# Where VectorE does its expert rows around each attention head: one chunk ahead of a head's finish instead of two chunks around it

## The chip, the cores and the metric

The kernel runs on one core of one Trainium2 chip. The metric is the device time of one execution, in microseconds (us); lower is better. TensorE is called PE here, VectorE DVE, ScalarE ACT, GpSimd POOL; SP starts the plain DMAs. PE's clock has two levels, 1.2 and 2.4 GHz; the profile gives the granted share, 0.50 or 1.00, or a mean between them.

## The reference

One inference step of a two-layer model on five blocks of 128 tokens: one block of context, four of latent tokens. Each layer has an attention part and a PEER part (a mixture of 16384 single-vector experts):

```python
x = layer_norm(ALPHA * x + g1 * merge_groups(outs, ...), ...)      # outs: gMLP, three attention groups
x = layer_norm(ALPHA * x + g2 * peer_ffn(x * (1 + sc2) + sh2, p), ...)
...
# peer_ffn, for each token: 8 heads x 16 experts picked by two top-16 searches
act = gelu(einsum('thkd,td->thk', peer_u[eid], xb))
out = einsum('thk,thkd->td', gate * act, peer_v[eid])
...
# attention: 12 heads in three groups of 4 (B neighbourhood, C latent, D sliding window)
pr = softmax(q @ k.T * scale + bias);  out = pr @ v
```

All of it is in float32. The vectors `peer_u[eid]` and `peer_v[eid]` are 4 KB each and differ for every token, so for a block of 128 tokens each of the 8 x 16 choices is a gather of 512 KB from `peer_u` and one from `peer_v`: 256 gathers for a block.

## The kernel before

The kernel is a list of steps, with a barrier after each. `step_input` projects a block, `step_attend_route(L, b, ...)` does the attention of block `b` in layer `L`, the output projection, both norms and the choice of the experts. The heavy part, the expert sums of an *earlier* block, is threaded through these steps as "rows". One row is one gather (512 KB, issued by POOL into a slot) and its use. A `u` row is a dot product with the token, on DVE (L603). A `v` row adds the gathered vector times a weight to a sum: every second one (k even) goes to PE as a product with a diagonal matrix (L571, the diagonal made by ACT in L545), the others to DVE (L613). The weights `wsel` of an expert head are made by DVE (L596) from ACT's gelu (L538), once all 16 `u` rows of that head are done.

Every engine has its own function `rows(share)`, which does that engine's part of all rows up to `share`/256 of the step's rows. So the *position* of the `rows` calls in each engine's program sets what stands between which attention instructions. Engines execute in order.

In an attention step there are NH = 12 heads `i` (0 to 3 group B, 4 to 7 C, 8 to 11 D). What each engine does of a head:

- PE `score(i)` (L1158, and L1159 for the context keys; L1161 in a context block): waits until head i-2 is finished (`pv_used`) since both use the same banks of PSUM.
- DVE `negate_max(i)` (L1324 to L1338): waits for `score(i)`, adds the bias, takes the maximum.
- ACT the exponential (L1248, L1250); PE the transposes (L1173); ACT copies them out (L1257, L1258); PE the product with the values (L1178), "PV" below.
- DVE `finish(i)` (L1347 to L1350): waits for PV, scales the output, and releases the banks: it is what `score(i+2)` waits for.

PE issues `score(i+1)` ahead of head i's transposes. With HS = `HEAD_SHARE` and MID = `HEAD_MID`, PE and ACT do rows up to `i*HS` ahead of head i's transposes or exponential, and up to `i*HS+MID` behind them, ahead of PV. `SHARES` sets HS by the number of expert heads that the step carries: 9 of 256 for 8 expert heads (9 rows a head), 7 for 4 (128 rows in all, so 3.5 rows a head), 5 for 5 (160 rows, 3.1 a head). Eight of the ten attention steps are latent blocks: per layer one with 4 expert heads and three with 8. Of the two context blocks the first carries no rows, the other 5 expert heads.

With 8 expert heads the order of the rows is 16 `u`, then `u`, `v`, `u`, `v`, ...: the first `v` of an expert head, ahead of which `wsel` is made, is row 17, 49 or 81 of the 108 that go with the attention, and the last `u` of that head three or two rows ahead of it (15, 46, 78). PE's rows are 17, 21, 25 and so on; DVE has three of every four. With 4 or 5 expert heads the rows come in blocks of 16 and the first 32 are all `u`.

Of the kernel before, what the change touches and what calls it, by code (L numbers as in the profile page):

```python
# [127 lines left out]
def build(nc, a):  # L128
    es = ExitStack()
    with es:  # L130
# [303 lines left out]
        def last_sum(dve, tiles):  # L434

            link = chain(dve, end_chain)
            link(dve.tensor_tensor(acc[:, :], acc[:, :], acc_ps, ALU.add))
            dve.wait_ge(end_in, 64)
            link(dve.tensor_tensor(acc[:, :], acc[:, :], tiles[1], ALU.mult))
            link(dve.scalar_tensor_tensor(acc[:, :], tiles[0], ALPHA, acc[:, :], ALU.mult, ALU.add))  # L440
            layer_norm(link, dve, acc[:, :], tiles[2], tiles[3], tiles[0], st12e, mve, vee[:, :], rstde[:, :],
                       end_var, end_rstd, 1).then_inc(end_done, 1)
# [11 lines left out]
        def experts_gpsimd_ended(pool, E):  # L454
            if E is not None and E.ended is not None:
                last_sum_rstd(pool)

        def experts_vector_ended(dve, E):
            if E is not None and E.begin:
                if E.ended is not None:  # L460
                    last_sum(dve, ended_tiles)

                    dve.wait_ge(end_done, 1)

                dve.memset(acc[:, :], 0.0).then_inc(acc_zero, 1)
# [589 lines left out]
        def step_attend_route(L, b, context, weights, E):  # L1055
# [6 lines left out]
            HEAD_SHARE, tail, q_share, route_share = SHARES[E.heads if E is not None else PH]  # L1062

            A_END = NH * HEAD_SHARE
            TAIL = [A_END + n for n in tail]
            HEAD_MID = HEAD_SHARE * 2 // 3
            ROUTE = [TAIL[-1] + min(i + 1, 4) * q_share + max(i - 3, 0) * route_share for i in range(12)]
            assert ROUTE[-1] <= 256

# [26 lines left out]
            def far(i, part, n=P):  # L1096

                return bank(2 + i % 2)[:, part * P:part * P + n]
# [5 lines left out]
            with nc.Block() as block:  # L1104
# [43 lines left out]
                def _(pe):  # L1148
# [15 lines left out]
                    for i in range(NH):  # L1164
# [9 lines left out]
                        last.then_inc(prT_done, 1)  # L1174
                        rows(i * HEAD_SHARE + HEAD_MID)
                        pe.wait_ge(prT_sb, i + 1)
# [54 lines left out]
                def _(act):  # L1231
                    rows = experts_scalar(act, E)
                    experts_x2_to_psum(act, E)
                    for i in range(NH):
# [23 lines left out]
                        act.copy(prT[:, i % 2, (nk - 1) * P:nk * P], far(i, 1)).then_inc(prT_sb, 1)  # L1258
                        rows(i * HEAD_SHARE + HEAD_MID)
                    rows(A_END)  # L1260
# [25 lines left out]
                def _(pool):  # L1286
# [3 lines left out]
                    for i in range(NH):  # L1290
                        if i == 1:
                            rows(HEAD_MID)
                            experts_gpsimd_ended(pool, E)
# [15 lines left out]
                def _(dve):  # L1309
                    link = chain(dve, dve_chain)  # L1310
                    rows, finish_experts = experts_vector(dve, E, in_psum=True)

                    def negate_max(i):
                        g, h = divmod(i, H)
                        mx, nm = small[:, i:i + 1], small[:, 16 + i:17 + i]
                        dve.wait_ge(s_done, i + 1)
                        plain = nk == 1 or g == 1
                        sc = MLA_SCALE if g == 1 else SCALE
                        if not plain:

                            if i >= 2:
                                dve.wait_ge(exp_done, i - 1)
                            bias = toep[:, h, :] if g == 0 else band[:, :]
                            dve.scalar_tensor_tensor(sS[:, i % 2, 0:lat], near(i, lat), sc, bias, ALU.mult, ALU.add)  # L1324
                            link(dve.tensor_scalar_mul(sS[:, i % 2, lat:lat + P], far(i, 0), sc))
                            link(dve.reduce_max(mx, sS[:, i % 2, :], AX))
                            sc = 1.0
                        elif nk > 1:
                            dve.reduce_max(small[:, 12 + h:13 + h], near(i, lat), AX)
                            link(dve.reduce_max(mx, far(i, 0), AX))  # L1330
                            link(dve.tensor_tensor(mx, mx, small[:, 12 + h:13 + h], ALU.max))
                        else:
                            link(dve.reduce_max(mx, far(i, 0), AX))
                        if g == 2:

                            link(dve.tensor_scalar(mx, mx, sc, sinks[:, h:h + 1], ALU.mult, ALU.max))
                            sc = 1.0
                        dve.tensor_scalar_mul(nm, mx, -sc).then_inc(negmax, 1)  # L1338

                    def finish(i):  # L1340
                        g, h = divmod(i, H)
                        l = small[:, 36 + i:37 + i]
                        dve.wait_ge(exp_done, i + 1)
                        if g == 2:
                            dve.wait_ge(sink_done, h + 1)
                        if g == 2 or g == 1 and nk > 1:
                            link(dve.tensor_tensor(l, l, small[:, 32 + h:33 + h], ALU.add))  # L1347
                        link(dve.reciprocal(small[:, 48 + i:49 + i], l))
                        dve.wait_ge(pv_done, i + 1)
                        dve.tensor_scalar_mul(ob[:, GW + i * HD:GW + (i + 1) * HD], out_of(i), small[:, 48 + i:49 + i]).then_inc(pv_used, 1)  # L1350
# [4 lines left out]
                    for i in range(NH):  # L1355
                        if i + 1 < NH:
                            negate_max(i + 1)
                        if i == 1:
                            experts_vector_ended(dve, E)
                        rows(i * HEAD_SHARE + HEAD_MID)  # L1360
                        finish(i)
                        rows((i + 1) * HEAD_SHARE)
                    rows(A_END)
                    dve.wait_ge(pv_used, NH)
                    dve.wait_ge(loaded2, 16 * 9)
# [141 lines left out]
        step_modulation(0, None, first=True)  # L1507
        step_input(0, 0, True, True, None)
        step_attend_route(0, 0, True, True, None)
        for L in range(DEPTH):  # L1510
            step_input(L, 1, False, True, Experts(L, 0, 0, 1, begin=True, landings=landings))
            for b in range(2, NBLK):
                step_input(L, b, False, False, Experts(L, 0, b - 1, 1, landings=landings))
            step_attend_route(L, 1, False, True, Experts(L, 0, NLAT, PH - NLAT, slots=DEEP, landings=landings))
            step_attend_route(L, 2, False, False, Experts(L, 1, 0, PH, begin=True, ended=0, slots=DEEP, landings=landings))
            for b in range(2, LAST):
                step_attend_route(L, b + 1, False, False, Experts(L, b, 0, PH, begin=True, ended=b - 1, slots=DEEP, landings=landings))
            if L + 1 < DEPTH:
                step_modulation(L + 1, Experts(L, LAST, 0, 2, begin=True, ended=LAST - 1, landings=landings))
                step_input(L + 1, 0, True, True, Experts(L, LAST, 2, 1, landings=landings))  # L1520
                step_attend_route(L + 1, 0, True, True, Experts(L, LAST, 3, PH - 3, end=True, slots=DEEP, landings=landings))
            else:
                step_experts_only(Experts(L, LAST, 0, PH, begin=True, ended=LAST - 1, slots=DEEP, landings=landings))
                step_last_sum(L, LAST)
# [102 lines left out]
```

## Time and profile before

| | |
|---|---|
| three runs | 5136.05, 5138.84, 5143.16 us; median 5138.84 |
| profiled execution | 5136.05 us, span 5134.2 us, mean granted clock 0.759 |
| busy share | DVE 67%, PE 58%, POOL 55%, ACT 12% |
| DMA | 1690 MB, 329 GB/s on average |

A share of busy time is an average over stages. The attention stretches lie, in us from the start of the span, at 665 to 757 and 3158 to 3251 (4 expert heads), 968 to 1120, 1406 to 1557, 1843 to 1994, 3464 to 3615, 3901 to 4055 and 4338 to 4489 (8 expert heads), and 2520 to 2593 (context block, 5 expert heads); each is counted from the first L1338 to the last L1350 of the step.

### The profile page before, as it was taken

What the parts mean: (1) busy time and instruction counts of PE and PEld (TensorE: products, weight loads), DVE (VectorE), ACT (ScalarE), POOL (GpSimd) and SP (SyncE); (2) the same over time, 40 slices, a digit from 0 to 9 for tenths busy, and PEclk for the clock granted to TensorE, in tenths of its full rate; (3) what the DMA queues carried; (4) which work ended last, traced back from release to release, by engine and by line L of the source; (5) the groups of instructions that cost most, each with busy time, mean ns of one, the idle gap of its engine ahead of it and who ended that gap; (6) DMA issues with size and microseconds to landing.
All of it is one profiled execution on the core that took longest, in us unless ns stands there. A gap on an engine that the chain in (4) does not pass through costs nothing. (4 is left out here: it accounts for less than half of the span.)

```text
span 5134.2 us, 34522 instructions
## 1 busy us (share of the span) xinstructions
PE 2998.4 (58%) x9560; PEld 1557.9 (30%) x9560; DVE 3429.4 (67%) x6877; ACT 633.6 (12%) x1577; POOL 2831.8 (55%) x2837
## 2 busy tenths in 40 slices
PE   7646866366366546557564577646554653664454
PEld 1333444234133223311232234423322331341111
DVE  1255667776786867773568556668686777869765
ACT  0101020120021111000111011112111101200000
POOL 1116645376566656644654465436664664765775
PEclk8778868688677768778777787777776886876667
DMA  8447789799899989989897778869998998998998
GB/s 328 164 163 249 259 326 349 278 372 387 306 401 353 365 343 357 390 320 372 318 383 272 288 244 322 308 254 404 351 373 333 360 399 305 404 355 308 378 393 336
DMA packets 439839, 1690.09 MB, mean 329 GB/s; under 512 B 53120, under 2 KB 66496, under 8 KB 427568
## 3 DMA queue, kind: packets, MB, share of 16 engines
q0 software_dynamic: 370528, 1353.39, 68.9%
q1 hardware_dynamic: 69120, 334.49, 16.7%
q8 instruction: 79, 1.29, 0.1%
q14 instruction: 112, 0.92, 0.0%
HBM read 1660.02 MB, written 33.95 MB: 330 GB/s over the span
## 5 line engine op out<-in xcount | busy, mean ns | idle before, releaser
L571 PE MATMUL ps<-ring,diag 128*128 128x512 f32 x1456 | 869.2, 742 | 829.2 <-ACT diag L545 732.0
L502 POOL DMA_INDIRECT ring<-in_peer_u,eid_s x728 | 790.4, 1086 | 528.1 <-DVE dots L603 297.2
L502 POOL DMA_INDIRECT ring<-in_peer_v,eid_s x728 | 743.3, 1021 | 429.1 <-PE ps L571 189.5
L502 POOL DMA_INDIRECT W<-in_peer_v,eid_s x552 | 570.9, 1034 | 330.5 <-issue 124.1
L571 PE MATMUL ps<-W,diag 128*128 128x512 f32 x1104 | 614.8, 695 | 228.3 <-DMA W<-in_peer_v,eid_s 156.2
L603 DVE CUSTOM_DVE_ANT_0 ring<-ring,ps 128x1024 f32<-128x1024 f32 x552 | 659.8, 1216 | 127.1 <-DMA ring<-in_peer_u,eid_s 124.6
L603 DVE CUSTOM_DVE_ANT_0 W<-W,ps 128x1024 f32<-128x1024 f32 x552 | 657.8, 1216 | 113.1 <-DMA W<-in_peer_u,eid_s 111.5
L571 PEld LDWEIGHTS ps<-ring,diag 128*128 128x128 f32 x1456 | 321.0, 235 | 1290.1 <-issue 1115.3
L502 POOL DMA_INDIRECT W<-in_peer_u,eid_s x552 | 547.8, 992 | 263.4 <-issue 126.2
L613 DVE SCALAR_TENSOR_TENSOR acc<-ring,wsel,acc 128x1024 f32<-128x1024 f32 x364 | 474.4, 1303 | 109.8 <-DMA ring<-in_peer_v,eid_s 77.2
L613 DVE SCALAR_TENSOR_TENSOR acc<-W,wsel,acc 128x1024 f32<-128x1024 f32 x276 | 355.5, 1288 | 51.0 <-DMA W<-in_peer_v,eid_s 26.1
L571 PEld LDWEIGHTS ps<-W,diag 128*128 128x128 f32 x1104 | 219.9, 212 | 536.1 <-issue 289.5
L869 PE MATMUL ps<-W,hT 128*128 128x512 f32 (+1 forms) x800 | 322.7, 565 | 30.5 <-DVE hT L999 22.0
L1210 PEld LDWEIGHTS ps<-hT,W 128*128 128x128 f32 x2560 | 298.1, 193 | 49.5 <-issue 33.6
L1210 PE MATMUL ps<-hT,W 128*128 128x128 f32 x2560 | 300.7, 277 | 19.1 <-ACT hT L1267 10.4
L545 ACT ACTIVATE diag<-ident,wsel 128x128 f32<-128x128 f32 x640 | 229.0, 398 | 670.8 <-PE ps L571 436.6
L603 DVE CUSTOM_DVE_ANT_0 ring<-ring,x2e 128x1024 f32<-128x1024 f32 x176 | 219.1, 1282 | 90.5 <-DMA ring<-in_peer_u,eid_s 89.7
L493 POOL COPY eid_s<-eid_e 128x16 uint32<-128x16 uint32 x80 | 21.4, 267 | 415.4 <-DMA eid_e<-expert_ids 335.4
L1158 PE MATMUL ps<-ktB,xs 64*128 64x512 f32 x64 | 49.3, 1130 | 321.2 <-DMA xs<-spill_state 198.9
L869 PEld LDWEIGHTS ps<-W,hT 128*128 128x128 f32 x800 | 150.8, 202 | 191.4 <-issue 166.1
L750 PE MATMUL ps<-W,condS 128*2 128x512 f32 x384 | 174.4, 615 | 48.4 <-DMA toep<-in_b_ada 48.3
L1173 PE MATMUL ps<-ident,big 128*128 128x128 f32 x504 | 104.1, 345 | 103.8 <-ACT big L1250 103.7
(212 smaller groups left out, 3194.3 us busy)
## 6 DMA issues: line engine op xcount, KB each, us to landing
W<-in_w_q SPq DMA_DIRECT2D x40, 2048.0 KB
W<-in_w_ada SPq DMA_DIRECT2D x24, 2048.0 KB
W<-in_w_out SPq DMA_DIRECT2D x10, 4096.0 KB, 30.8
W<-in_w_in SPq DMA_DIRECT2D x16, 2048.0 KB, 11.3
ring<-in_peer_u,eid_s POOLq DMA_INDIRECT x728, 8.6
ring<-in_peer_v,eid_s POOLq DMA_INDIRECT x728, 6.6
toep<-mod_rows SPq DMA_DIRECT2D x20, 512.0 KB, 8.9
aux<-mod_rows SPq DMA_DIRECT2D x19, 512.0 KB, 10.3
```

The lines of the kernel that those rows point to most:

```text
L493: pool.tensor_copy(eid_s[:, h % 4, :], eid_e[:, ds((E.first + h) * TOPK, TOPK)]).then_inc(ids_staged, 1)
L502: pool.indirect_dma_start(slot(E, r), None, a["peer_u"] if kind == "u" else a["peer_v"], bass.IndirectOffsetOnAxis(ap=eid_s[:, h % 4, k:k ...
L545: act.activation(diag[:, n % DIAGS, :], ident[:, :], ACT.Copy, scale=wsel[:, h % 2, k:k + 1]).then_inc(diag_done, 1)
L571: last = pe.matmul(acc_ps[:, c * 512:(c + 1) * 512], diag[:, (E.by_pe[r] - 1) % DIAGS, :], slot(E, r)[:, c * 512:(c + 1) * 512], start=Fal ...
L603: dve.tensor_tensor_reduce(out=slot(E, r), in0=slot(E, r), in1=x2, scale=1.0, scalar=0.0, op0=ALU.mult, op1=ALU.add, accum_out=dots[:, h % ...
L613: dve.scalar_tensor_tensor(acc[:, :], slot(E, r), wsel[:, h % 2, k:k + 1], acc[:, :], ALU.mult, ALU.add).then_inc(used_dve, 1)
L750: last = pe.matmul(bank(c % NB, parts=2), condS[:, k, :], ada[:, c % NB, k, :], start=(k == 0), stop=(k == KD - 1))
L869: last = pe.matmul(bank(c, n), hT[:, k, :], w_in[c][:, k, :], start=(k == 0), stop=(k == KD - 1))
L1158: pe.matmul(near(i, lat), q, k[:, k0 * P:k0 * P + lat], start=True, stop=True)
L1173: last = pe.transpose(into, pr[:, i % 2, s * P:(s + 1) * P], ident[:, :])
L1210: last = pe.matmul(bank(2 + i % 2)[:, g * P:(g + 1) * P], w_q[c][:, k, g * P:(g + 1) * P], hT[:, k, :], start=(k == 0), stop=(k == KD - 1))
```

## The change

Two edits in `step_attend_route`. `HEAD_MID` goes from two thirds to half of `HEAD_SHARE`, rounded down: 6 to 4, 4 to 3, 3 to 2. All engines use it. And in DVE's loop the rows that came behind `finish(i)`, up to `(i+1)*HS`, are taken away, and the rows up to `i*HS` now stand ahead of `finish(i)`, right before those up to `i*HS+MID`.

```diff
-            HEAD_MID = HEAD_SHARE * 2 // 3
+            HEAD_MID = HEAD_SHARE // 2
...
                         if i == 1:
                             experts_vector_ended(dve, E)
+                        rows(i * HEAD_SHARE)
                         rows(i * HEAD_SHARE + HEAD_MID)
                         finish(i)
-                        rows((i + 1) * HEAD_SHARE)
                     rows(A_END)
```

DVE's order in the first step with 8 expert heads, before the change, from head 4's finish (L1350) to `negate_max(6)` (L1329 and on):

```order
L1347 TENSOR_TENSOR small<-small 128x1
L1348 RECIPROCAL small<-small 128x1
L1350 TENSOR_SCALAR aux<-ps,small 128x64
L603 ISA W,dots<-W,ps 128x1024
L603 ISA dots 128x1
L613 SCALAR_TENSOR_TENSOR acc<-W,wsel,acc 128x1024
L603 ISA W,dots<-W,ps 128x1024
L603 ISA dots 128x1
L1329 TENSOR_REDUCE small<-ps 128x1
L1330 TENSOR_REDUCE small<-ps 128x1
```

The same place after the change:

```order
L1347 TENSOR_TENSOR small<-small 128x1
L1348 RECIPROCAL small<-small 128x1
L1350 TENSOR_SCALAR aux<-ps,small 128x64
L1329 TENSOR_REDUCE small<-ps 128x1
L1330 TENSOR_REDUCE small<-ps 128x1
L1331 TENSOR_TENSOR small<-small 128x1
L1338 TENSOR_SCALAR small<-small 128x1
L596 TENSOR_TENSOR wsel<-gel,gates_e 128x16
L603 ISA ring,dots<-ring,ps 128x1024
```

The three rows between a head's finish and the next `negate_max` are gone from there; all of a head's rows now stand between `negate_max(i+1)` and `finish(i)`.

PE's order in the same step before the change, from `score(6)` through head 5's transposes (L1173) and PV (L1178) to `score(7)`; each L571 pair is one row of the experts:

```order
L1158 MATMUL ps<-ktC,xs 128x512
L1159 MATMUL ps<-ktC,xs 128x128
L1173 MATMUL ps<-ident,big 128x128 x5
L571 MATMUL ps<-W,diag 128x512 x2
L571 MATMUL ps<-ring,diag 128x512 x2
L1178 MATMUL ps<-vC,big 128x64 x5
L1158 MATMUL ps<-ktC,xs 128x512
L1159 MATMUL ps<-ktC,xs 128x128
```

And after it:

```order
L1158 MATMUL ps<-ktC,xs 128x512
L1159 MATMUL ps<-ktC,xs 128x128
L571 MATMUL ps<-W,diag 128x512 x2
L1173 MATMUL ps<-ident,big 128x128 x5
L571 MATMUL ps<-W,diag 128x512 x2
L1178 MATMUL ps<-vC,big 128x64 x5
L1158 MATMUL ps<-ktC,xs 128x512
L1159 MATMUL ps<-ktC,xs 128x128
L571 MATMUL ps<-ring,diag 128x512 x4
L1173 MATMUL ps<-ident,big 128x128 x5
```

Row 49, the first that needs the weights of the second expert head, stood ahead of head 5's PV; it now stands behind `score(7)`, ahead of head 6's transposes. PE's scores, transposes and PVs keep their order.

## Rows read from the trace of the kernel before

**Rows 1.** The page: the span.

```profile
span 5134.2 us, 34522 instructions
```

**Rows 2.** Stretches: busy PE, PEld, DVE, ACT, POOL; PEclk, DMA share, GB/s.

```profile
968.40:1119.80 151.40, 96.46 (x316) 54.03 (x316) 130.97 (x239) 36.11 (x92) 102.70 (x102) 0.79 1.02 402
1008.60:1119.80 111.20, 79.11 (x273) 43.25 (x271) 93.28 (x174) 28.76 (x78) 85.54 (x84) 0.89 1.02 404
665.40:745.30 79.90, 61.05 (x192) 42.82 (x193) 59.22 (x136) 24.76 (x61) 35.75 (x40) 0.52 0.94 368
```

**Rows 3.** Waits in 968.4:1119.8 (8 expert heads): total us, times, longest.

```profile
PE ps L1158 <- DVE aux L1350: 28.7, 10, 16.3
DVE aux L1350 <- PE ps L1178: 14.9, 5, 4.2
```

**Rows 4.** Timeline of DVE, 8 expert heads: start, length, instruction, [idle before].

```profile
1024.46 0.28 DVE L1350 TENSOR_SCALAR aux<-ps,small 128x64 f32<-128x64 f32 x1
...
1027.19 0.68 DVE L1329 TENSOR_REDUCE small<-ps 128x1 f32<-128x512 f32 x1
...
1028.37 1.21 DVE L603 CUSTOM_DVE_ANT_0 ring<-ring,ps 128x1024 f32<-128x1024 f32 x1
...
1032.03 1.22 DVE L603 CUSTOM_DVE_ANT_0 W<-W,ps 128x1024 f32<-128x1024 f32 x1
...
1036.24 0.28 DVE L1350 TENSOR_SCALAR aux<-ps,small 128x64 f32<-128x64 f32 x1 [2.72 <-PE ps L1178]
1036.44 1.21 DVE L603 CUSTOM_DVE_ANT_0 W<-W,ps 128x1024 f32<-128x1024 f32 x1
```

**Rows 5.** Timeline of PE, same stretch, clock at 1.00.

```profile
1016.17 1.88 PE L571 MATMUL ps<-W,diag 128*128 128x512 f32 x4
...
1037.61 0.38 PE L1159 MATMUL ps<-ktC,xs 96*128 96x128 f32 x2
```

**Rows 6.** Timeline of DVE, earlier heads of the same step.

```profile
1003.66 0.69 DVE L1324 SCALAR_TENSOR_TENSOR big<-ps,toep 128x512 f32<-128x512 f32 x1 [0.34 <-DVE wsel L596]
...
1005.50 1.21 DVE L603 CUSTOM_DVE_ANT_0 ring<-ring,ps 128x1024 f32<-128x1024 f32 x1
...
1014.59 0.28 DVE L1350 TENSOR_SCALAR aux<-ps,small 128x64 f32<-128x64 f32 x1 [2.17 <-PE ps L1178]
```

**Rows 7.** Timeline of PE there, clock at 0.50.

```profile
1003.49 3.78 PE L565 MATMUL ps<-acc,ident 128*128 128x512 f32 x4
```

**Rows 8.** Timeline of ACT there.

```profile
1003.76 1.28 ACT L1250 ACT_TABLE_LOAD   x1
1005.06 0.83 ACT L1250 ACTIVATE big<-big,small 128x640 f32<-128x640 f32 x1
...
1010.26 0.59 ACT L1257 COPY big<-ps 128x512 f32<-128x512 f32 x1 [4.28 <-PE ps L1173]
```

**Rows 9.** Waits of DVE in 665.4:757.3 (4 expert heads).

```profile
DVE aux L1350 <- PE ps L1178: 12.0, 8, 4.8
DVE big L1324 <- PE ps L1159: 5.1, 5, 1.5
DVE small L1329 <- PE ps L1159: 3.2, 4, 1.5
DVE ring L603 <- DMA ring<-in_peer_u,eid_s: 2.1, 2, 1.8
```

**Rows 10.** Timeline of DVE, 4 expert heads.

```profile
709.73 0.28 DVE L1350 TENSOR_SCALAR aux<-ps,small 128x64 f32<-128x64 f32 x1 [0.56 <-PE ps L1178]
```

**Rows 11.** Timeline of PE there, clock at 0.50.

```profile
712.00 0.63 PE L1159 MATMUL ps<-ktC,xs 96*128 96x128 f32 x2
```

**Rows 12.** Timeline of DVE, context block.

```profile
2558.08 0.28 DVE L1350 TENSOR_SCALAR aux<-ps,small 128x64 f32<-128x64 f32 x1
```

**Rows 13.** Timeline of PE, context block.

```profile
2558.51 0.77 PE L1161 MATMUL ps<-ktC,xs 96*128 96x128 f32 x2 [3.62 <-DVE aux L1350]
```

**Rows 14.** Waits of DVE in 2519.5:2592.5 (context block).

```profile
DVE ring L603 <- DMA ring<-in_peer_u,eid_s: 17.0, 5, 12.3
```

**Rows 15.** Waits of DVE in 1204.3:1405.6, routing stretch of the same step.

```profile
DVE W L603 <- DMA W<-in_peer_u,eid_s: 8.3, 5, 2.6
DVE acc L613 <- DMA ring<-in_peer_v,eid_s: 7.4, 2, 5.0
DVE ring L603 <- DMA ring<-in_peer_u,eid_s: 4.9, 4, 1.3
```

## The prediction

> **What bounds the kernel now.** I read the page first and then left its averages, since the change touches the attention stretches alone. The table of stretches [rows 2] is the view to start from: in the 151.4 us of an attention with 8 expert heads DVE is busy 131.0 us, and the reader should see that no other compute engine comes near. The waits of that stretch [rows 3] say what DVE's idle time is: 14.9 us in five waits of a head's finish for PE's PV, and no wait for a DMA at all. The 5.5 us that remain are spaces of under 1 us between instructions. So DVE sets the length there, though the DMA engines are full (share 1.02): the gathers come just fast enough. The row of PE in the same view (28.7 us, ten times, for L1350) shows the loop through both engines: `score(i+1)` cannot begin before `finish(i-1)`. The timeline of DVE [rows 4] shows what covers this today: head 3 is finished at 1024.46, DVE does three positions of rows, and `negate_max(5)` starts at 1027.19 with no idle time, since its score has been done meanwhile. With 4 expert heads the waits [rows 9] are of both kinds: 12.0 us at the finish and 8.3 us (5.1 + 3.2) for the score, at a clock of 0.52 [rows 2]. There a head is shorter and the loop through PE is already visible.
>
> **The change: what is moved.** DVE's instructions and their number stay the same; only their order changes, and that of a few PE and ACT rows. So durations cancel, and only waits are to be counted. I count per attention stretch.
>
> **Gap after each finish, 8 expert heads.** `negate_max(i+1)` now stands directly behind `finish(i-1)`, for i = 1 to 10: ten times a stretch. Its score cannot be early, because PE is released by that very finish. From the start of L1350 to the end of L1159 it is 37.99 - 36.24 = 1.75 us at the full clock (1037.61 + 0.38 [rows 5], 1036.24 [rows 4]), and 712.63 - 709.73 = 2.90 us at the low one [rows 10, 11]. Add 0.05 for the signal, subtract the 0.20 that DVE spends in the finish itself (1036.24 to 1036.44 [rows 4]): DVE idles 1.6 us at the full clock, 2.75 at the low one. Heads 0 and 1 come while the clock is low: 2 x 2.75 = 5.5. The other eight lie in a stretch with a mean clock of 0.89 [rows 2], which is low for 22% of the time: 1.6 + 0.22 x 1.15 = 1.85 each, 14.8. Together 20.3 us. Nothing hides it: DVE has no other instruction to do in its order, and ahead it holds 130 us of work.
>
> **Waits at the finish, 8 expert heads.** Before: 14.9 us. Now the whole 9 positions of rows stand ahead of the finish. Three positions after the last take 32.03 - 28.37 = 3.66 us for three DVE rows [rows 4], 1.22 a row; seven rows are 8.5 us, and `negate_max` is 1.18 (27.19 to 28.37). PE needs after the score two rows of 1.88 [rows 5], the transposes, and from the copy to the finish 4.33 with one of these rows in it (1010.26 [rows 8] to 1014.59 [rows 6]): some 7 us against DVE's 9.7. So an ordinary head waits no more, and the 2.7 us before head 4 goes. What stays are the heads in which `wsel` is made, as ACT and PE stand still until DVE has done the last `u` row:
> - Head 2 (row 17). The rows up to `2*HS` = 18 stand ahead of head 2's exponential on ACT and now come behind `finish(1)` on DVE. From finish(1): score 2.9, `negate_max(3)` 1.84 (1003.66 to 1005.50 [rows 6]), rows 13 to 16 at 1.22 give 9.7; then `wsel` and a diagonal 0.6, table load and exponential 2.2 [rows 8], transposes about 1, copy to finish 4.33: 17.8 at the full clock. The low clock adds 1.9 for each of two PE rows (3.78 [rows 7] against 1.88 [rows 5]) less what is hidden: up to 22. DVE is ready at 9.7 + 0.2 + 3 x 1.22 = 13.6. The wait is 4 to 8.5 us; I take 6.5, as the clock is low when this head begins. Before, 2.1.
> - Head 5 or 6 (row 49) and head 9 (row 81). Row 49 now lies behind `score(7)` and has six DVE rows behind it instead of one, so the 3.9 us wait shrinks to some 1.5; row 81 likewise from 4.0 to some 1.3.
>
> Sum 9.3, a gain of 5.6. A stretch of 8 expert heads so grows by 20.3 - 5.6 = 14.7, taken as 15: six of them, 90 us. Bounds: all gaps at the full clock and head 2 at its best, 16 - 14.9 + 7 = +8; all at the low clock, 27.5 and no gain at the finish, +27.
>
> **4 expert heads, two stretches.** The clock is 0.50 nearly throughout. Nine gaps of 2.75 and one of 1.6, 26.4 us, take the place of the 8.3 us of waits for the score: +18.1. The waits for gathers in front (2.1) and the short waits at the finish (0.5 each) go, about -5; but the exponential of head 5 now comes behind the gelu that needs row 15, which stands behind `negate_max(6)`: +3.5. Sum 17 each, 34; bounds 11 and 24.
>
> **5 expert heads, one stretch.** Gap: 2558.51 + 0.77 - 2558.08 = 1.20 us [rows 12, 13], idle 1.05. Ten would be 10.5; the first two heads wait for gathers anyway (17.0 us [rows 14]), so 8. The context block with no rows is unchanged, and so is all outside these loops. At the start of a step DVE does 4 rows ahead of the norm of the block before, not 6, and POOL gathers as far as these; I cost that at nothing, since a ring of 16 is filled behind it either way; if not, it is two rows, 2.4 us, a step.
>
> **Sum.** 90 + 34 + 8 = 132 us on the profiled execution's 5136 (span 5134.2 [rows 1] and 2 around it): 5268. The median of the runs is 2.8 higher; I say 5270.
>
> **The clock, weighed.** In the 8-head stretch it is 0.89 from 1008.6 on, in the 4-head stretch 0.52, though PE is busy 61 of 80 us there [rows 2]. The change makes PE stand still longer ahead of each score: some 10 us of work at the full clock per 12 becomes less dense. The Trainium skill, "TensorE: Matmul & The Clock Gate", section "HAM oscillation — how this bites in real kernels", says that bursts of products with waits between them let the gate fall, so that each burst begins slow. By that the eight later gaps would be 2.75 too (+7 a stretch) and PE's rows slow, and the 8-head stretch would grow by 25. The trace agrees in part: with 4 expert heads the clock never rises. As a mechanism of this kernel it is the first rival.
>
> **Rivals.**
> 1. The clock stays at 0.50 through the 8-head attention. For: rows 2, the 4-head stretch. Against: the 2.25 rows a head that PE has here and not there. At the low clock the loop through PE (2.9 + 2 x 3.78 + transposes, copy and PV, about 4.5: 15 us) is longer than DVE's (12 us), so DVE waits again at the finish. +26 a stretch: 156 + 34 + 8, about 5335.
> 2. The gaps appear but are given back: the gathers, which run at a DMA share of 1.02, get ahead, and the waits for gathers of the routing stretch (8.3 + 7.4 + 4.9 = 20.6 us [rows 15]) shrink. For: they are late there. Against: they come 85 us after the attention, the ring holds no more than 16 rows in either kernel, and the SP loads that crowd them are the same. If half goes: -10 a step, 5210.
> 3. The other side: the gaps are paid by the finish waits in full. Ten gaps against 14.9 us break even at 1.49 us each. If DVE idles only as long as in the context block, 1.05, and no finish waits any more, the 8-head stretch gains 4.4 us, 26 in all, and a 4-head stretch breaks even: about 5110. Against: the 1.75 us are PE's own work on the score, and the `wsel` heads can't be without a wait.
>
> **Chances.** The forecast (5225 to 5310) 0.70, rival 1 0.14, rival 2 0.10, rival 3 0.03; 0.03 are left for no change. What this kernel's measurement can tell from no change is about 0.2%, 10 us. Faster 0.03, same 0.03, slower 0.94. Range: 5205 to 5335; it takes in most of rivals 1 and 2.
>
> **What would show it.** Right: in the changed trace L1324 or L1329 idles for PE L1159, ten times a stretch, 1.6 to 2.8 us each; the L1350 waits are three or four instead of five, the longest at head 2; the 8-head stretch lasts 162 to 172 us, the 4-head one some 108, the context one some 81; everything outside keeps its length. Wrong: if `negate_max` does not idle; if the granted clock of these stretches is far from 0.79 (rival 1, or better than before); or if the routing stretch gets shorter by what the attention lost.

## The result and the profile after

The changed kernel takes 5289.8 us, median of four runs (5277.8 to 5296.5), against 5141.0 for the kernel before on the same chip: a ratio of 1.0288, 95% interval 1.0274 to 1.0302, or 149 us more. The forecast was 132 us more. The profiled executions have spans of 5286.6 and 5134.2 us, 152.4 apart.

The first view to read is again the table of stretches, now of the changed kernel; its columns are the stretch, busy PE, PEld, DVE, ACT and POOL, the granted clock, the DMA share and GB/s. The stretches run as before from a step's first L1338 to its last L1350: two with 8 expert heads, then one with 4, then the context block.

```profile
982.10:1152.40 170.30, 102.64 (x316) 56.49 (x316) 129.56 (x235) 36.10 (x92) 99.05 (x101) 0.75 0.94 355
1436.80:1606.50 169.70, 103.68 (x316) 56.69 (x316) 129.45 (x235) 36.11 (x92) 99.05 (x101) 0.74 0.95 355
...
662.20:769.70 107.50, 71.47 (x237) 49.13 (x238) 65.77 (x149) 28.10 (x71) 41.57 (x45) 0.57 0.78 294
...
2590.20:2670.60 80.40, 24.99 (x65) 14.99 (x66) 49.15 (x120) 15.59 (x49) 44.77 (x49) 0.52 1.02 405
```

Against [rows 2] the stretch with 8 expert heads is 170.3 us long and was 151.4, and DVE's busy time in it is 1.4 us less (two positions of rows have moved behind the last finish). So DVE does the same work and stands still for 19 us more. The DMA share went from 1.02 to 0.94, and DVE waits for no gather in that stretch, as before. With 4 expert heads the stretch is 107.5 us, and was 91.9.

Where DVE stands still is in its waits, here of the first stretch with 8 expert heads (total us, times, longest); [rows 3] is its counterpart:

```profile
DVE aux L1350 <- PE ps L1178: 14.4, 3, 5.4
DVE big L1324 <- PE ps L1159: 13.0, 6, 2.7
DVE small L1329 <- PE ps L1159: 8.5, 4, 2.7
```

Ten waits for the score, 21.5 us, where there were none. The waits of a finish are 14.4 us in three heads; they were 14.9 in five. The timeline of DVE shows one gap at either level of the clock, the first behind head 1's finish (the low level: the L1159 ahead of it takes 0.63 us), the second behind head 2's (the high level, 0.39 us):

```profile
1014.81 0.28 DVE L1350 TENSOR_SCALAR aux<-ps,small 128x64 f32<-128x64 f32 x1
1017.75 0.69 DVE L1324 SCALAR_TENSOR_TENSOR big<-ps,toep 128x512 f32<-128x512 f32 x1 [2.66 <-PE ps L1159]
...
1033.46 0.28 DVE L1350 TENSOR_SCALAR aux<-ps,small 128x64 f32<-128x64 f32 x1 [5.23 <-PE ps L1178]
1035.24 0.69 DVE L1329 TENSOR_REDUCE small<-ps 128x1 f32<-128x512 f32 x1 [1.50 <-PE ps L1159]
```

In [rows 4] 2.73 us lay between the start of the finish and that of `negate_max` too, but filled with rows and without idle time. Here it is 2.94 and 1.78 us, with nothing in between.

Over the whole span the waits of DVE add up to the loss. In the kernel before:

```profile
DVE aux L1350 <- PE ps L1178: 132.3, 62, 5.9
...
DVE aux L1379 <- POOL rstd L1297: 71.7, 10, 10.4
...
DVE small L1333 <- PE ps L1161: 25.9, 12, 10.1
...
DVE big L1324 <- PE ps L1159: 10.2, 10, 1.5
...
DVE small L1329 <- PE ps L1159: 7.1, 9, 1.5
```

In the changed kernel:

```profile
DVE aux L1350 <- PE ps L1178: 137.1, 40, 7.6
...
DVE big L1324 <- PE ps L1159: 108.3, 48, 2.7
...
DVE small L1329 <- PE ps L1159: 70.4, 32, 2.7
...
DVE aux L1379 <- POOL rstd L1297: 58.6, 10, 8.1
...
DVE small L1333 <- PE ps L1161: 35.8, 22, 10.1
```

Waits for a score grew by 161.4 us in latent blocks (178.7 against 17.3) and 9.9 in the context block. Those for PV grew by 4.8, and the wait at L1379 for POOL shrank by 13.1. Together that is 163 us, against the 152.4 that the span grew; the difference came back in small parts, 8 us of it in waits for gathers (the four lines of L603 and L613 together).

### The profile page after: what moved, and what is told of

It reads as the page before. It is cut to its first block and busy times, and to the rows that moved or that the text cites. A ratio compares the mean times of both kernels' runs of the same rounds, so it can differ in the third digit from the quotient of the medians.

```text
span 5286.6 us, 34528 instructions
## 1 busy us (share of the span) xinstructions
PE 3032.0 (57%) x9560; PEld 1575.4 (30%) x9560; DVE 3434.8 (65%) x6877; ACT 633.4 (12%) x1577; POOL 2815.9 (53%) x2837
## 5 line engine op out<-in xcount | busy, mean ns | idle before, releaser
L571 PE MATMUL ps<-ring,diag 128*128 128x512 f32 x1456 | 875.8, 747 | 844.8 <-ACT diag L545 748.7
L571 PE MATMUL ps<-W,diag 128*128 128x512 f32 x1104 | 618.8, 698 | 234.2 <-DMA W<-in_peer_v,eid_s 164.6
L603 DVE CUSTOM_DVE_ANT_0 ring<-ring,ps 128x1024 f32<-128x1024 f32 x552 | 658.4, 1217 | 142.4 <-DMA ring<-in_peer_u,eid_s 139.5
L603 DVE CUSTOM_DVE_ANT_0 W<-W,ps 128x1024 f32<-128x1024 f32 x552 | 655.6, 1217 | 102.0 <-DMA W<-in_peer_u,eid_s 100.7
L571 PEld LDWEIGHTS ps<-ring,diag 128*128 128x128 f32 x1456 | 320.7, 235 | 1296.8 <-issue 1126.0
L613 DVE SCALAR_TENSOR_TENSOR acc<-ring,wsel,acc 128x1024 f32<-128x1024 f32 x364 | 474.2, 1303 | 99.1 <-DMA ring<-in_peer_v,eid_s 69.5
L613 DVE SCALAR_TENSOR_TENSOR acc<-W,wsel,acc 128x1024 f32<-128x1024 f32 x276 | 354.8, 1286 | 50.0 <-DMA W<-in_peer_v,eid_s 24.7
L571 PEld LDWEIGHTS ps<-W,diag 128*128 128x128 f32 x1104 | 224.3, 218 | 544.2 <-issue 295.8
L869 PE MATMUL ps<-W,hT 128*128 128x512 f32 (+1 forms) x800 | 324.2, 567 | 31.4 <-DVE hT L999 22.1
L1210 PE MATMUL ps<-hT,W 128*128 128x128 f32 x2560 | 300.6, 277 | 19.4 <-ACT hT L1267 10.4
L603 DVE CUSTOM_DVE_ANT_0 ring<-ring,x2e 128x1024 f32<-128x1024 f32 x176 | 219.1, 1283 | 87.7 <-DMA ring<-in_peer_u,eid_s 86.7
L1324 DVE SCALAR_TENSOR_TENSOR big<-ps,toep 128x512 f32<-128x512 f32 x32 | 22.1, 689 | 249.9 <-DMA band<-in_c_band 207.4
## 6 DMA issues: line engine op xcount, KB each, us to landing
W<-in_w_in SPq DMA_DIRECT2D x16, 2048.0 KB, 10.1
```

The lines of the kernel that those rows point to most:

```text
L571: last = pe.matmul(acc_ps[:, c * 512:(c + 1) * 512], diag[:, (E.by_pe[r] - 1) % DIAGS, :], slot(E, r)[:, c * 512:(c + 1) * 512], start=Fal ...
L603: dve.tensor_tensor_reduce(out=slot(E, r), in0=slot(E, r), in1=x2, scale=1.0, scalar=0.0, op0=ALU.mult, op1=ALU.add, accum_out=dots[:, h % ...
L613: dve.scalar_tensor_tensor(acc[:, :], slot(E, r), wsel[:, h % 2, k:k + 1], acc[:, :], ALU.mult, ALU.add).then_inc(used_dve, 1)
L869: last = pe.matmul(bank(c, n), hT[:, k, :], w_in[c][:, k, :], start=(k == 0), stop=(k == KD - 1))
L1210: last = pe.matmul(bank(2 + i % 2)[:, g * P:(g + 1) * P], w_q[c][:, k, g * P:(g + 1) * P], hT[:, k, :], start=(k == 0), stop=(k == KD - 1))
```

## The experiments

Two theories stood against each other. **Theory G**: the loss is the gap, because `negate_max(i+1)` stands directly behind the finish that its score waits for. **Rival M**: the loss is the other placement of PE's and ACT's rows by the smaller `HEAD_MID`, and the lower clock that comes of it. Four kernels were timed together.

**The smaller HEAD_MID alone.**

```diff
-            HEAD_MID = HEAD_SHARE * 2 // 3
+            HEAD_MID = HEAD_SHARE // 2
```

> HEAD_MID halved as in the change, DVE's loop as before it (rows behind the finish). PE's, ACT's and POOL's programs are those of the changed kernel. Theory G (the loss is the gap: negate_max directly behind the finish that its score waits for): no gap is left, since five positions of rows stand between finish(i-1) and negate_max(i+1); DVE's waits for the score in an 8-head attention go from 21.5 us to about 0, and the time is that of before or a little less, 5095 to 5145, as row 49 no longer stands ahead of head 5's PV. Rival M (the loss is the placement of PE's and ACT's rows by the smaller HEAD_MID, and the clock that comes of it): most of the 149 us stays, 5240 or more.

Measured: 5116.4 us against 5130.8, ratio 0.9974 (0.9962 to 0.9987). PE, ACT and POOL run exactly the programs of the changed kernel, and the loss is gone; there is a small gain. Rival M falls. DVE's waits in the first stretch with 8 expert heads, up to just ahead of its last finish (which waits 1.2 us more), have no line for a score any more:

```profile
DVE aux L1350 <- PE ps L1178: 13.1, 4, 4.6
DVE ring L603 <- DMA ring<-in_peer_u,eid_s: 0.7, 1, 0.7
DVE acc L409 <- POOL rstde L446: 0.7, 1, 0.7
```

**The new loop alone.**

```diff
-            HEAD_MID = HEAD_SHARE // 2
+            HEAD_MID = HEAD_SHARE * 2 // 3
```

(against the changed kernel)

> DVE's loop as in the change, HEAD_MID as before (6, 4, 3). Theory G: ten gaps of 1.5 to 2.65 us a stretch as in the changed kernel (21.5 us), finish waits within 5 us of its 14.2; 5260 to 5300. Rival M: most of the loss goes, under 5200.

Measured: 5271.9 us, ratio 1.0269 (1.0252 to 1.0286). The waits for the score are 13.0 and 8.3 us in the first 8-head stretch, as in the changed kernel; those of a finish 13.6. The loop carries the loss by itself.

**The gap covered again.**

```diff
+            COVER = 2 if HEAD_SHARE == 5 else 3
...
                         rows(i * HEAD_SHARE + HEAD_MID)
                         finish(i)
+                        rows(i * HEAD_SHARE + HEAD_MID + COVER)
```

(against the changed kernel)

> The changed kernel, but DVE does two or three positions of rows more directly behind each finish (3, 3 and 2 positions for 8, 4 and 5 expert heads), which the next head's chunk then lacks. Theory G: two DVE rows last 2.4 us and cover a score that takes 1.5 to 2.65: waits for the score fall to under 3 us in an 8-head stretch; 5110 to 5170 in all. With 4 expert heads one or two rows cover 1.1 to 2.3 us of the 2.65. If the gap were instead made good by anything else (the finish waits growing by the same), the time stays above 5230.

Measured: 5116.3 us, ratio 0.9971 (0.9960 to 0.9983). In the 8-head stretches the wait for the score is gone; in the two with 4 expert heads 9.1 and 7.9 us of it stay, about as before the change (8.3 and 8.7). Three positions behind the finish, two or three of them DVE rows, are enough with 8 expert heads.

**One position of cover**, the dose between none and three (the line above with COVER = 1).

> As e3_cover, but one position of rows behind each finish in place of three: a dose between the changed kernel (none) and e3_cover. Theory G: with 8 expert heads the one position is a DVE row in seven of the ten gaps, so 1.22 us each come off, some 8.5 us a stretch; with 4 expert heads one row of 1.14 in five of ten gaps, 5.7 a stretch; context block some 5.7. Together 51 + 11 + 6 = 68 off the 149: ratio to before about 1.0155 (1.012 to 1.019). Rival S (any row behind the finish restores the old order of the engines, so that the loss goes at once): ratio under 1.005.

Measured: 5175.3 us, ratio 1.0080 (1.0063 to 1.0097). It is neither the 1.0155 that I expected (1.012 to 1.019) nor rival S: the cover took off more than I had said. The waits of the first 8-head stretch:

```profile
DVE aux L1351 <- PE ps L1179: 12.8, 3, 7.4
DVE big L1325 <- PE ps L1160: 6.8, 6, 1.5
DVE small L1330 <- PE ps L1160: 3.3, 4, 2.2
```

The score waits are 10.1 us in place of 21.5, a drop of 11.4 where I had 8.5. I had counted a DVE row in seven of the ten gaps; it is eight (row 13 is still a `u` row, on DVE). In the trace the gaps are 0.3 to 0.4, or 1.5, and one of 2.2: a covered gap is 1.14 shorter (1.52 for 2.66, 0.37 for 1.50), which makes 9.1. The other 2.3 I read as a higher clock, 0.77 in that stretch against 0.75, so that fewer gaps have the long form; no run isolates it. By the steps, the 8-head ones are 10 to 21 us shorter than in the changed kernel, 87 in all where I had 51: about 14 of the 36 more are score waits, and 21 are waits at the finish, which I had left as they were and which fell too (from 16.8, 14.5 and 17.2 us to 10.1, 10.1 and 11.0 in the last three of these stretches). Why those fell was not tested.

**PE's rows earlier, DVE as before** (`DVE_MID = HEAD_SHARE * 2 // 3` for DVE's chunk, the halved `HEAD_MID` for all others, the old loop).

> DVE exactly as in the kernel before (6 of 9 positions ahead of the finish), PE, ACT and POOL with the halved HEAD_MID. Theory G: no gap; head 5's wait at the finish (3.9 us before, for row 49 ahead of its PV) is gone, as DVE is two rows further when PE comes to PV; finish waits of an 8-head stretch under 10 us; 5090 to 5140. Rival M: as in the first run, 5240 or more.

Measured: 5134.7 us, ratio 1.0002 (0.9992 to 1.0012). Theory G holds, since there is no loss; but a gain was due that did not come. The finish waits did fall, from 14.9 us to 6.7 in the first 8-head stretch and from 132.3 to 70.9 over the span. Most of that came back as waits for gathers. Before:

```profile
DVE ring L603 <- DMA ring<-in_peer_u,eid_s: 214.4, 120, 12.3
...
DVE W L603 <- DMA W<-in_peer_u,eid_s: 111.5, 72, 5.2
```

In this kernel:

```profile
DVE ring L603 <- DMA ring<-in_peer_u,eid_s: 249.3, 142, 12.2
...
DVE W L603 <- DMA W<-in_peer_u,eid_s: 122.9, 97, 5.1
...
DVE aux L1380 <- POOL rstd L1298: 82.0, 10, 12.9
...
DVE aux L1351 <- PE ps L1179: 70.9, 53, 5.8
```

With those of the `v` rows counted too, the waits for gathers grew by 42 us (429.2 to 471.4) of the 61 that the finish waits lost. In the 8-head stretches, which had no wait for a gather before, they are 4.4 to 9.6 us each; the first is 148.7 us long where it was 151.4. The rest of its gain was lost behind it: from the first L1338 to the normalised output (L1379, here L1380) it takes 166.7 us, against 166.2. DVE reaches its variance (L1376) earlier and then waits longer for POOL, 12.88 us for 10.39 (82.0 against 71.7 over the span), as the timelines of POOL show. This kernel:

```profile
1126.12 0.93 POOL L502 DMA_INDIRECT ring<-in_peer_v,eid_s  x1 [0.30 <-issue]
1127.36 0.94 POOL L502 DMA_INDIRECT W<-in_peer_u,eid_s  x1 [0.30 <-issue]
1128.60 0.94 POOL L502 DMA_INDIRECT W<-in_peer_v,eid_s  x1 [0.30 <-issue]
1129.84 0.94 POOL L502 DMA_INDIRECT W<-in_peer_u,eid_s  x1 [0.30 <-issue]
1131.09 0.94 POOL L502 DMA_INDIRECT W<-in_peer_v,eid_s  x1 [0.31 <-issue]
1132.05 1.05 POOL L1298 TENSOR_TENSOR rstd<-ve,neg_half 128x4 f32<-128x4 f32 x1
```

Gathers stand ahead of the power of the norm (L1297, here L1298: the variance to the power of -0.5) in POOL's order, one each 1.24 us, with nothing to wait for ("issue"). DVE asked for the power at 1120.25. POOL's queue, not DVE, ends the attention of this step. In the run with the smaller `HEAD_MID` alone DVE waits there for 8 to 11.6 us in the steps with 8 expert heads too; what that kernel would gain without this wait was not run.

**The tables of ACT.** The finish waits of the changed kernel were 14.4 us where I had forecast 9.3. One cause was tested alone: ACT's gelu for the experts replaced by a copy.

```diff
-                        act.activation(gel[...], dots[...], ACT.Gelu_apprx_tanh).then_inc(gelu_sel, 1)
+                        act.activation(gel[...], dots[...], ACT.Copy).then_inc(gelu_sel, 1)
```

> The changed kernel, leaving out the gelu of the experts' dot products (a copy in its place), which leaves out the two table loads of 1.28 us on ACT around each. Theory T (the finish waits of the wsel heads, 14.4 us in the first 8-head stretch where I forecast 9.3, are long because gelu, two table loads and the exponential stand in one row ahead of the transposes): the waits at heads 2, 6 and 9 shrink by 1.3 to 2.6 us each, to 7 to 10 us a stretch, and the gaps stay at about 21. Rival C (they are long because of the low clock alone): the waits stay above 12.

One run: 5270.7 us. The finish waits of the first 8-head stretch are 10.6 us (14.4 in the changed kernel), the score waits 21.7, the clock 0.75 as in the changed kernel. It falls between the two expectations, just over the 7 to 10 of theory T and under rival C's 12. Over the six stretches the finish waits are 10.1 to 12.3 us, where they were 13.9 to 17.2: gelu's table loads carry some 4 us of a stretch (3.8 in the first), and the rest stands with the same low clock. What ACT does at head 9 of the changed kernel:

```profile
1119.71 1.28 ACT L538 ACT_TABLE_LOAD   x1 [11.79 <-DVE dots L603]
1121.00 0.22 ACT L538 ACTIVATE gel<-dots 128x16 f32<-128x16 f32 x1
1121.23 1.28 ACT L1246 ACT_TABLE_LOAD   x1
```

**Towards a faster kernel.** First a mixture: e3's order in the steps with 8 expert heads, all others as before the change.

> A candidate to beat both kernels: in the attention with 8 expert heads PE, ACT and POOL take HEAD_MID 4 and DVE does 4 positions ahead of the score's wait and three behind the finish, as in e3_cover; with 4 and 5 expert heads all is as before the change. Expected 0.994 to 0.998 of before: e3_cover measured 0.997 and lost a few us in its 4-head stretches (shorter cover for a score of 2.65). If the gain of e3_cover was not in the 8-head stretches, 0.999 to 1.001.

Measured: 5118.0 us, ratio 0.9974 (0.9960 to 0.9987), no better than the simpler ones. Then POOL's queue was put to the test, by moving the power of the norm ahead of the last gathers of the attention:

```diff
-                    rows(A_END)
                     pool.wait_ge(var_done, 1)
                     pool.tensor_tensor(rstd[:, :], ve[:, :], neg_half[:, :], ALU.pow).then_inc(rstd_done, 1)
+                    rows(A_END)
```

> The kernel before, with POOL's power of the norm put ahead of its last gathers for the attention (those up to A_END) instead of behind them. Theory P (with 8 expert heads the way from the last finish to the normalised output is set by POOL's queue: after DVE's variance at 1124.2 it still issues eight gathers at 1.24 us each, 10.4 us, before the power): the wait of 10.4 us at L1379 falls to some 2, six times, 50 us in all: 5075 to 5095 against before's 5135, unless the gathers that are now late stop DVE later by as much. Rival D (the DMA engines, at a share of 1.02, set the pace, and what POOL issues later lands later): 5120 or more, with new waits for gathers.

> e6_mix with the same move. If both gains add (0.3% and some 1%): 0.985 to 0.990 of before. Rival D: 0.997.

> e4_split_mid (PE and ACT with the halved HEAD_MID, DVE as before) with the same move. In e4_split_mid the finish waits fell from 14.9 to 6.7 us a stretch and the time did not, as the wait at L1379 grew from 10.4 to 12.9. Theory P: that gain now comes through, 0.982 to 0.989 of before, and this run is at least as fast as e8_early_pow. Rival D: no faster than e8_early_pow and not under 0.995.

| kernel | us | ratio to before (5129.7) | interval |
|---|---|---|---|
| before, early power | 5081.5 | 0.9913 | 0.9893 to 0.9932 |
| e6_mix, early power | 5051.2 | 0.9849 | 0.9820 to 0.9877 |
| e4_split_mid, early power | 5058.3 | 0.9855 | 0.9839 to 0.9872 |

Theory P holds. DVE's wait for the power, over the whole span of the kernel before with the early power, is a sixth of the 71.7 us, and those for the gathers of `u` rows grew little (223.2 and 113.5 for 214.4 and 111.5):

```profile
DVE ring L603 <- DMA ring<-in_peer_u,eid_s: 223.2, 115, 11.0
...
DVE aux L1350 <- PE ps L1178: 137.1, 64, 6.1
DVE W L603 <- DMA W<-in_peer_u,eid_s: 113.5, 79, 4.3
...
DVE aux L1379 <- POOL rstd L1296: 11.7, 10, 1.2
```

The gain of the earlier PE rows, which was worth nothing with POOL's queue behind it (1.0002), is worth 0.6% without it (0.9855 for 0.9913). Rival D is right in part there: of the 64 us by which the finish waits fell (137.1 to 73.3), 39 came back as waits for gathers, and the kernel got 23 us faster. In e4_split_mid with the early power:

```profile
DVE ring L603 <- DMA ring<-in_peer_u,eid_s: 239.5, 140, 11.0
...
DVE W L603 <- DMA W<-in_peer_u,eid_s: 130.2, 101, 5.0
...
DVE aux L1351 <- PE ps L1179: 73.3, 54, 6.1
```

The last two kernels beat both the kernel before and the changed one; which of them is the faster their intervals do not say.

## Why the prediction came out as it did

- **Size and sign.** 132 us forecast, 149 measured, inside the range; slower, as forecast, by the mechanism named. By the steps of the trace (from one step's first L1338 to the next one's) the growth is 17.5, 20.5, 19.0, 19.2, 18.5 and 18.3 us for 8 expert heads, 16.9 and 17.1 for 4, and 8.6 for the context block; 3 us less ahead of the first of these steps. The forecast had 15, 17 and 8. That the sum is only 17 us off is in part luck: a gain of 34 us that it counted at the finish was not there (below), and 13 us that it did not count came back at POOL's wait.
- **The gap** was right: 1.50 and 2.66 us for the 1.6 and 2.75 worked out (some lie between), ten in each stretch, 21.5 for 20.3. Shown by the first three experiments: the loop alone brings the loss, the smaller `HEAD_MID` alone does not, and two or three rows behind the finish remove it.
- **The waits at the finish** are the term that was mis-sized: 14.4 us a stretch for 9.3, so that the gain of 5.6 us a stretch, 34 over six, was not there. Head 2 came as said (5.2 us for 6.5, the short waits of other heads gone). Heads 6 and 9 waited 3.8 and 5.4 us where I had 1.5 and 1.3, for which the prediction gives a reason (rows moved) but no sum. The trace shows gelu's table load behind DVE's dots at head 9, and the run without it puts 3.8 us of this stretch on the loads. That the low clock makes up the rest is read from the profile and was not tested alone.
- **The steps with 4 expert heads and the context block** came to 17 and 8.6 us, as worked out. Their gaps are 25.4 us in the waits of 662.2 to 769.7 (14.8 + 10.6), for 26.4, and the waits for gathers in front are gone. In the context block all ten gaps are there, 9.5 us, and 2.8 us of its waits for gathers went.
- **The clock** fell a little, to 0.73 to 0.76 in the six stretches from 0.77 to 0.79, and rival 1 (low throughout, 5335) did not come. The section of the Trainium skill that I weighed ("TensorE: Matmul & The Clock Gate", "HAM oscillation — how this bites in real kernels") points the same way: PE stood still more (busy for 102.6 us of 170.3 in the first of them, and 96.5 of 151.4 before), and its mean clock was lower. No run isolates the one from the other. By the trace only some of the gaps are long ones: in the first of these stretches five of the ten are about 2.5 us or more.
- **Rival 2**, a gain from gathers in the routing stretch, did not come. In the first of these stretches (1234 to 1436.8, and 1204.3 to 1405.6 before) the waits for gathers are 22.1 us, and were 21.1; of the 8 us that they lost over the span, 7 lie in the attention of the steps with 4 and 5 expert heads. **Rival 3** had the gap at 1.05 us; in the latent blocks it is 1.5 at the least.
- **A statement that was wrong with little harm to the number:** "DVE sets the length there". DVE ends each head, but in the kernel before the attention of a step with 8 expert heads ends with POOL's queue. For a change that makes DVE later this mattered by little: in the changed kernel DVE's wait for POOL at L1379 shrank to 8.1 us and gave back 13 us in all. For one that makes DVE earlier, the gathers took the larger part of the gain and POOL's queue the next. The wait of 10.4 us at L1379 for a 1.05 us operation of POOL was in the profile, outside the stretches that I read.
- **A misreading with no effect that the traces show:** the prediction has DVE do "4 rows ahead of the norm of the block before, not 6". By the traces it did 9 before the change, as three rows behind head 0's finish also stood ahead of that norm, and 4 after it. In the first step with 8 expert heads that norm waits 0.7 us for POOL in either kernel.

## What to carry to other kernels

When filler work is moved in an in-order engine, ask of each instruction that frees a buffer what its own engine does next: if that next instruction needs what the freed buffer lets another engine do, the whole round trip is idle time, and filler as long as the round trip has to stand between the two. Here 2.4 us of filler per head was worth 2.9% of the kernel. And before a gain on the busiest engine is counted, ask whether its inputs will come earlier too, and follow the step to its end through the other engines' queues. Here 42 of 61 us saved at the finish turned into waits for gathers, and 10 into a longer wait for a tiny operation behind seven or eight gathers on POOL; moving that operation was worth three times as much as the tuning of the order.

## What was not expected of the hardware

POOL issues gathers of 128 vectors at 1.24 us each, back to back. In the 8-head stretch of 151.4 us of the kernel before, 98 of them are issued; with the 22 us of "issue" between them POOL is taken for some 125 us: nearly as full as DVE (131), though the view of stretches shows it busy for 103. The DMA engines have a share of 1.02 in that stretch, and time saved at the finish there turned into waits for gathers for the larger part, while the early power, behind the stretch, took 0.9% off with 11 us more of such waits on `u` rows. I read this as DMA engines with no time to spare inside the stretch; that was not tested alone.
